# Streaming encoder step: final squares summed part by part, half of the output turned back on TensorE, first input tile loaded alone, sample tiles of the mixer turned earlier

**Trace summary.** How to read it: one execution, slowest core, us unless ns; L and a number is a source line. 1 busy time by engine, 2 the same in 40 slices (tenths; PEclk the granted TensorE clock), 3 DMA queues, 4 the chain that set the end, 5 groups by cost and what they waited for, 6 DMA issues and landing times.

```text
span 2496.6 us, 27081 instructions
## 1 busy us (share of the span) xinstructions
PE 2454.8 (98%) x11170; PEld 2003.2 (80%) x11170; DVE 1024.1 (41%) x1573; ACT 618.9 (25%) x971; POOL 199.1 (8%) x298
## 2 busy tenths in 40 slices
PE   7999999999999999999999999999999999999996
PEld 6888888888887888888888788788788788888885
DVE  5343343333445234444543423433433532344444
ACT  5121121121132223322422112112112222232221
POOL 1101001001001000000010210210210100000000
PEclk9999999999999999999999999999999999999997
DMA  5343243243243333223242432432432433322322
GB/s 200 101 121 116 76 121 116 75 122 116 76 122 113 105 97 106 75 79 110 85 146 68 137 109 68 136 109 68 137 108 68 142 118 98 110 73 83 93 68 93
DMA packets 175355, 259.85 MB, mean 104 GB/s; under 512 B 15872, under 2 KB 121920, under 8 KB 173952
## 3 DMA queue, kind: packets, MB, share of 16 engines
q1 hardware_dynamic: 143296, 173.71, 22.8%
q0 software_dynamic: 21264, 71.11, 8.5%
q10 hardware_dynamic: 10672, 13.30, 2.2%
HBM read 221.30 MB, written 36.76 MB: 103 GB/s over the span
## 4 chain that ended last, share of the span: by engine, by line
PE 98%; DVE 1%; DMA 0%; issue 0%; POOL 0%; ACTq 0%; ACT 0%; DVEq 0%; POOLq 0%
PE acc L1218 88%; PE side L1218 8%; PE osb L1412 1%; DVE HT L1208 0%; DMA Z<-in_x_t 0%; PE side L1275 0%; PE side L1375 0%; PE side L1319 0%; PE osb L1218 0%; DVE Wlo L754 0%; DVE Ss L984 0%; DVE Alo L758 0%; PE side L1349 0%; DVE st L962 0%; DVE Sp L978 0%
## 5 line engine op out<-in xcount | busy, mean ns | idle before, releaser
L1218 PE MATMUL acc<-Ahi,Whi 128*128 128x512 f32 x2048 | 815.8, 398 | 16.5 <-DVE Wlo L754 14.6
L1218 PE MATMUL acc<-Alo,Whi 128*128 128x512 f32 x2048 | 799.2, 390 | 0.0
L1218 PE MATMUL acc<-Ahi,Wlo 128*128 128x512 f32 x2048 | 798.7, 390 | 0.0
L430 ACT ACTIVATE Whi<-raw 128x1024 fp32r<-128x1024 f32 x320 | 338.9, 1059 | 1532.8 <-PE acc L1218 1518.7
L754 DVE TENSOR_TENSOR Wlo<-raw,Whi 128x1024 fp32r<-128x1024 f32 x320 | 392.2, 1226 | 783.8 <-ACT Whi L430 783.8
L1218 PEld LDWEIGHTS acc<-Ahi,Whi 128*128 128x128 f32 x2048 | 385.1, 188 | 103.7 <-DVE Wlo L754 14.6
L1218 PE MATMUL acc<-Whi,Ahi 128*128 128x512 f32 x1152 | 455.2, 395 | 0.0
L1218 PEld LDWEIGHTS acc<-Alo,Whi 128*128 128x128 f32 x2048 | 385.0, 188 | 82.3
L1218 PE MATMUL acc<-Whi,Alo 128*128 128x512 f32 x1152 | 448.6, 389 | 0.0
L1218 PE MATMUL acc<-Wlo,Ahi 128*128 128x512 f32 x1152 | 448.2, 389 | 0.0
L1218 PEld LDWEIGHTS acc<-Ahi,Wlo 128*128 128x128 f32 x2048 | 385.4, 188 | 77.3 <-issue 1.0
(11 more groups left out here) (163 smaller groups left out, 1370.8 us busy)
## 6 DMA issues: line engine op xcount, KB each, us to landing
raw<-in_w_in SPq DMA_DIRECT2D x384, 256.0 KB, 3.0
raw<-in_w_out SPq DMA_DIRECT2D x128, 256.0 KB, 3.3
raw<-in_w_pg SPq DMA_DIRECT2D x128, 256.0 KB, 3.3
Ss<-in_state_ret POOLq DMA_DIRECT2D x64, 256.0 KB, 5.2
out_new_ret_sample<-Ss POOLq DMA_DIRECT2D x64, 256.0 KB, 3.0
X<-kv_parts ACTq DMA_DIRECT2D x16, 384.0 KB, 5.4
kv_parts<-stage ACTq DMA_DIRECT2D x16, 256.0 KB, 2.4
Z<-in_x_t POOLq DMA_DIRECT2D x4, 1024.0 KB, 5.6
```

The costliest lines, as they stand in the source:

```text
L430: nc.scalar.activation(Whi[:, p % 2], raw[:, p % 2], ACT.Copy).then_inc(w_hi, 1)
L1218: return nc.tensor.matmul(out, lhsT, rhs, start=start, stop=stop)
```

**Old kernel.**

- time, median of 3 runs: 2498.5 us (2498.35 to 2498.62)
- the profiled execution's own time, its span: 2498.42 us, 2496.6 us
- TensorE busy: 2454.8 us (98%)
- VectorE, ScalarE, GpSimd busy: 1024.1, 618.9, 199.1 us
- first matmul starts: 14.64 us
- granted TensorE clock, 2440 to 2467 us: 1.00
- the same, 2467 to 2469 us, and after 2469 us: 0.61, then 0.50
- first and last store of the result issued: 2481.63 and 2491.72 us
- DMA, 2470 us to the end: 5.24 MB, about 400 GB/s while it runs
- four transposes in a row on TensorE: 0.66 us

**Reference program.**

```python
def layer(h, p_i, hist, S0, offset, ...):
    hn = rmsnorm(h, g_mix)
    z = hn @ w_in                                   # 2048 -> 6 x 1024
    u, gp, q, k, v, gr = jnp.split(z, 6, axis=-1)
    y_pool, new_hist = pool_mix(u, hist, offset, w_pool, pool_scale)
    y_pool = y_pool * silu(gp)
    o, S_new = retention(rotary(q), rotary(k) * RET_DK ** -0.5, v, S0)
    o = group_norm(o) * g_gn * silu(gr)
    h = h + concat([y_pool, o]) @ w_out             # 2048 -> 2048
    gate = sigmoid(rmsnorm(h, g_ple) @ w_pg)        # 2048 -> 2048
    h = h + gate * (p_i @ w_ple)
    return h, new_hist, S_new
...
return rmsnorm(h, g_final), new_hists, new_states   # prompt and sample
```

**Change tried.** The first group of input tiles is cut to one tile, the second too, and GpSimd waits for the first before it issues its loads. The first four sample tiles of the mixer's output product are turned at step 7 of the last gate stream instead of at its end, and two residues (tiles 10 and 11 of the order) are made in the output stream instead. In the last stream ScalarE scales tiles 0 to 7 of `HT` by the final weights; after it TensorE turns these back to tokens on partitions, and ScalarE scales them by the root of each token on the way out of PSUM, into a second result array. Tiles 8 to 15 go the old way. The matmuls of the final sums run square by square and wait for each by itself; the last additions of the residual stand between the gate products. The mean for the prompt is read straight from PSUM, and its power is taken apart from that of the sample.

```diff
-            u += [("o", l, h, 0), ("d", l, h, 0)] + [("ds", l, h, b) for b in range(4)]
+            u += [("o", l, h, 0), ("d", l, h, 0)] + ([("s", l, 1, 0)] if h == HEADS - 1 else [])
+            u += [("ds", l, h, b) for b in range(4)]
...
-        u += [("s", l, 1, 0), ("s", l, 1, 1), ("ot", l, 3, 0), ...
+        u += [("s", l, 1, 1), ("ot", l, 3, 0), ...
...
-X_GROUPS = ((0, 2), (2, 4), (4, 8), (8, 12), (12, 16))
+X_GROUPS = ((0, 1), (1, 2), (2, 4), (4, 8), (8, 12), (12, 16))
+KTOK = 8
...
         @block.gpsimd
         def _(po):
+            po.wait_ge(x_in[0], 32)
             for c in range(2, len(X_GROUPS)):
                 load_x(po, c)
...
-            rsqrt(2 * DEPTH + 1)
+            for i, cols in enumerate((slice(0, NPT), slice(NPT, NT))):
+                if i == 0:
+                    po.wait_ge(side_free, freed("sum", 2 * DEPTH))
+                else:
+                    po.wait_ge(ms_done, 2 * DEPTH + 1)
+                settle(po)
+                nc.gpsimd.tensor_tensor(rstd[:, cols], ms[:, cols], mhalf[:, cols], ALU.pow).then_inc(rstd_done, 1)
...
# ScalarE, VectorE and TensorE, last gate stream and output stream
-                    if 10 <= s:
+                    if 10 <= s < 14:
                         conv_hi(3 * l + 1, s - 4)
-                    if s == 15:
+                    if s == 7:
                         t_hi(l, 1, 0)
...
-                    for i in {3: (12,), 5: (13,), 7: (14,), 8: (15,)}.get(s, ()):
+                    for i in {1: (10,), 2: (11,), 3: (12,), 5: (13,), 7: (14,), 8: (15,)}.get(s, ()):
                         conv_hi(3 * l + 1, i)
...
# ScalarE, last stream and end
+                    if g == G_OUT - 1 and l + 1 == DEPTH and s >= 9:
+                        for k in {9: (0,), 10: (1,), 11: (2,), 12: (3,), 13: (4,), 14: (5,), 15: (6, 7)}[s]:
+                            ac.wait_ge(sq_done, 2 * DEPTH * KT + 12)
+                            nc.scalar.activation(HT[:, k], HT[:, k], ACT.Copy,
+                                                 scale=par[:, PC_FIN + k:PC_FIN + k + 1]).then_inc(g_done, 1)
...
+            ac.wait_ge(rstd_done, 2 * DEPTH + 1)
+            for i in range(2 * NPT):
+                t, part = divmod(i, 2)
+                ac.wait_ge(yt_ready, i + 1)
+                nc.scalar.activation(y_tok[t // 2][:, t % 2, part * NW:(part + 1) * NW], turned_bank(i), ACT.Copy,
+                                     scale=rstd[:, t:t + 1]).then_inc(yt_done, 1)
...
# VectorE, end
-            mean_square(2 * DEPTH)
+            evac(("sum", 2 * DEPTH), lambda bank: nc.vector.tensor_scalar(
+                ms[:, 0:NPT], bank[:, 0:NPT], 1.0 / D, EPS, ALU.mult, ALU.add))
...
-            for k in range(KT):
+            for k in range(KTOK, KT):
...
# TensorE, end
-                for t in range(NPT):
-                    for i, part in enumerate(parts):
-                        last = mm(bank[:, t:t + 1], part[:, t * P:(t + 1) * P], ones[:, 0:1],
-                                  i == 0, i == len(parts) - 1)
+                for i, part in enumerate(parts):
+                    if i:
+                        pe.wait_ge(sq_done, nn * KT + 12 + i)
+                    for t in range(NPT):
+                        last = nc.tensor.matmul(bank[:, t:t + 1], part[:, t * P:(t + 1) * P], ones[:, 0:1],
+                                                start=(i == 0 and t == 0), stop=(i == len(parts) - 1),
+                                                skip_group_check=True)
...
+            def turn_back(i):
+                t, part = divmod(i, 2)
+                bank = turned_bank(i)
...
+                for k in range(4):
+                    last = nc.tensor.transpose(bank[:, k * P:(k + 1) * P], HT[:, 4 * part + k, t * P:(t + 1) * P],
+                                               ident[:])
+                last.then_inc(yt_ready, 1)
+            for i in range(3):
+                turn_back(i)
             sums(2 * DEPTH)
+            for i in range(3, 5):
+                turn_back(i)
             rows(2 * DEPTH)
+            for i in range(5, 2 * NPT):
+                turn_back(i)
...
# SyncE, stores
-            for k in range(0, KT, 2):
-                sp.wait_ge(y_done, k + 2)
-                sp.dma_start(a["y_prompt_t"][:, k:k + 2], HT[:, k:k + 2]).then_inc(y_out, 16)
+            for i in range(NPT):
+                for k in (KTOK + 2 * i, KTOK + 2 * i + 1):
+                    sp.wait_ge(y_done, k - KTOK + 1)
+                    sp.dma_start(a["y_prompt_t"][:, k - KTOK], HT[:, k]).then_inc(y_out, 16)
+                sp.wait_ge(yt_done, 2 * i + 2)
+                sp.dma_start(a["y_prompt"][i * P:(i + 1) * P, :], y_tok[i // 2][:, i % 2]).then_inc(y_out, 16)
```

More of the change, by code:

```diff
@@ L74, in side_units @@
             u += [("k", l, h, i) for i in range(3)] + [("sc", l, h, 0), ("sc", l, h, 1)]
-            u += [("o", l, h, 0), ("d", l, h, 0)] + [("ds", l, h, b) for b in range(4)]
+            u += [("o", l, h, 0), ("d", l, h, 0)] + ([("s", l, 1, 0)] if h == HEADS - 1 else [])
+            u += [("ds", l, h, b) for b in range(4)]
             u += [("o", l, h, 1), ("d", l, h, 1), ("o", l, h, 2), ("d", l, h, 2), ("ds", l, h, 4)]
             u += [("o", l, h, 3), ("d", l, h, 3)] + [("ds", l, h, b) for b in range(5, 8)]
-        u += [("s", l, 1, 0), ("s", l, 1, 1), ("ot", l, 3, 0), ("ot", l, 3, 1), ("s", l, 1, 2), ("s", l, 1, 3)]
+        u += [("s", l, 1, 1), ("ot", l, 3, 0), ("ot", l, 3, 1), ("s", l, 1, 2), ("s", l, 1, 3)]
         u += [("s", l, 2, j) for j in range(4)]
@@ L194, in build @@
         last_sq = (qT[:, 0, 0:NP], qT[:, 1, 0:NP], kT[:, 0, 0:NP], kT[:, 1, 0:NP])
+        y_tok = [m[:].rearrange(s).rearrange("p (t n) -> p t n", t=2)
+                 for m, s in ((raw, "p a b n -> p (a b n)"), (XF, "p a n -> p (a n)"))]
         gfin_lo = cs[:].rearrange("p a n -> p (a n)")
@@ L204, in build, with turned_bank @@
         osb = psum("osb", [P, NW])
+        def turned_bank(i):
+            return (osb[:], *(acc[:, t] for t in range(NT)))[i % 6]
         kv_parts = nc.dram_tensor("kv_parts", [P, 3, NW], F32, kind="Internal").ap()
@@ L237, in build @@
         y_done, ys_first, ys_last, y_out = sem("y_done"), sem("ys_first"), sem("ys_last"), sem("y_out")
+        g_done, yt_ready, yt_done = sem("g_done"), sem("yt_ready"), sem("yt_done")
         w_in_v = a["w_in"].rearrange("l (k p) (s c) -> l p k s c", p=P, s=6)
@@ L293, in _ @@
             sp.dma_start(ys[:, D - NW:D], HS[:, D - NW:D]).then_inc(y_out, 16)
-            sp.wait_ge(y_out, 16 * (KT // 2 + 2))
+            sp.wait_ge(y_out, 16 * (KT - KTOK + NPT + 2))
         @block.gpsimd
         def _(po):
+            po.wait_ge(x_in[0], 32)
             for c in range(2, len(X_GROUPS)):
@@ L722, in _ @@
                                  accum_out=ssq[:, 3:4]).then_inc(ssq_done, 1)
+            ac.wait_ge(rstd_done, 2 * DEPTH + 1)
[4 more added lines that the diff above has]
+                                     scale=rstd[:, t:t + 1]).then_inc(yt_done, 1)
             ac.wait_ge(gmul_done, 2)
-            ac.wait_ge(rstd_done, 2 * DEPTH + 1)
+            ac.wait_ge(rstd_done, 2 * DEPTH + 2)
             nc.scalar.activation(HS[:, 0:D - NW], HS[:, 0:D - NW], ACT.Copy, scale=rstd[:, NPT:NT]).then_inc(ys_first, 1)
@@ L1123, in split_wple, with gate_ple @@
                     nc.vector.tensor_tensor(wple_lo, wple, wple_hi.bitcast(F32), ALU.subtract).then_inc(wple_low, 1)
-                def gate_ple(g):
+                def gate_ple(g, then=lambda t: None):
                     q, n = l * G_LAYER + Q_PG + g, l * G_OUT + g
@@ L1145, in gate_ple @@
                         scaled(q, t + 2, stage[:, t])
+                        then(t)
                     for t in (2, 3, 4):
                         gated_tile(t)
+                        then(t)
                 def add_ple(g):
@@ L1193, in _, with add_tile @@
                     stream(l * G_LAYER + Q_PG + g, lambda s: later_pg_jobs(s, g))
-                    gate_ple(g)
-                for t in range(NT):
+                    if g < G_OUT - 1:
+                        gate_ple(g)
+                def add_tile(t):
                     ve.wait_ge(gated, ((l + 1) * G_OUT - 1) * NT + t + 1)
@@ L1198, in _ @@
                     nc.vector.tensor_tensor(out, out, Z[:, t], ALU.add).then_inc(h_new, 1)
-            mean_square(2 * DEPTH)
-            diagonals(2 * DEPTH)
+                gate_ple(G_OUT - 1, add_tile)
+            evac(("sum", 2 * DEPTH), lambda bank: nc.vector.tensor_scalar(
+                ms[:, 0:NPT], bank[:, 0:NPT], 1.0 / D, EPS, ALU.mult, ALU.add))
+            ve.wait_ge(ssq_done, 2 * DEPTH * G_OUT + G_OUT)
+            mean(nc.vector.tensor_tensor(ssq2[:], ssq[:, 0:2], ssq[:, 2:4], ALU.add))
+            mean.wait()
+            mean(nc.vector.tensor_tensor(msum[:, NPT:NT], ssq2[:, 0:1], ssq2[:, 1:2], ALU.add))
+            mean.wait()
```

(44 more changed lines are left out.)

**Outcome.** Run time went down by 0.54%.

The changed kernel takes 2484.86 us (median of 5 runs, 2484.67 to 2485.69) against 2498.57 us before: 13.7 us less, a ratio of 0.9946 (95% interval 0.9936 to 0.9956). The forecast of 2483 us was 1.9 us low, and the time lies within its range of 2479.5 to 2487.5 us.

What follows compares the result with a forecast made beforehand. TensorE was taken to bound the kernel between its first and last stream, leaving gains at the two ends and few stops: 5 + 2.3 + 8.3 = 15.6 us, from 2498.5 to 2483 us, range 2479.5 to 2487.5 us.

Steps and rivals of the forecast that it cites:

- The end: After the last stream: earlier sums, mean read straight from the sums, and faster row broadcast move the first store about 8.3 us earlier.
- The start: Before the first matmul: one-tile first group with GpSimd's loads held lands about 5 us earlier; worth 5 us.
- strongest danger: Input tiles held back by GpSimd's wait come late, and mid-stream sample transposes block side banks: 20 us cost, 2503 us; slower 0.02.
- The mixer: Passage from last gate stream to output stream, each layer: sample tiles turned eight steps earlier remove 2.3 us of 3.1.
- The stores: Final stores: 5.24 MB at roughly 400 GB/s take 13.1 us, so doubling the producers buys nothing more.
- The first: Final sums: following the squares, only the last four matmuls remain behind the last square, about 1.3 us; 6.9 us saved.
- the second step: Row broadcast after the sums: falls from 2.06 us to about 1.1 us if the transposes keep the clock up.

**Why the total came out near the forecast, and where the forecast of the end failed.**

**What made the kernel faster.** The 13.7 us come from three places at which TensorE stood or the end waited. The end gave most, about 6.0 us: from VectorE's first read of the last stream's products to the end of the span it takes 33.6 us where it took 39.6 us. The main part of that is that the matmuls of the final sums no longer all stand behind the last square: with the old order put back into the changed kernel it took 2488.33 us instead of 2484.86 us, 3.5 us more (its executions spread over 3.2 us). The other pieces of the end were not run alone; in the traces the last square comes 0.6 us sooner, the mean read straight from PSUM saves 0.5 us, and the way from GpSimd's power to the first store 0.8 us. The start gave 4.3 us: put alone into the old kernel, the first tile loaded by itself with GpSimd's loads held behind it took 2494.11 us instead of 2498.41 us. The earlier sample transposes of the mixer gave 3.4 us, alone in the old kernel 2494.99 us. 4.3 and 3.4 us leave 6.0 us of the 13.7 us for the end, which is what the traces of the end show by themselves.

**The start** was forecast at 5 us, because the first tile had to land among all the other loads. The reason held, the size was a little high: alone in the old kernel the edit brought the landing from 9.53 to 5.29 us and the first matmul from 14.64 to 10.40 us, and the time fell by 4.3 us. In the changed kernel's trace the tile landed in 4.75 us and the first matmul came at 9.85 us, but TensorE then waited about 0.2 us for a weight tile that landed at 31.2 us, behind the held loads; that is the late load which the forecast named as its strongest danger, at a size that hardly counts. Over the five traces with both halves of this edit, the first product of the samples' output comes 4.0 to 5.0 us sooner than before. Both halves of the edit are needed: with the small groups but without GpSimd's wait the tile landed in 7.14 us and the kernel took 2487.68 us. The Trainium skill says in "DMA: Bandwidth & Descriptors", section "Rules for kernel authors", that loads issued from several engines all run on the same 16 DMA engines and interleave. By that rule a load that is wanted first is slowed by those of other queues, and the traces agree: 7.14 us with GpSimd's loads beside it, 4.75 to 5.29 us without.

**The mixer** was forecast at 2.3 of 3.1 us of waits. The mechanism held: the sample's transposes waited behind VectorE's work on the states, and eight steps earlier they do not; 1.8 us of the waits had no named releaser in the rows, and they too fell, to 0.4 us. The term was sized too low. With this part alone the waits fell by 2.7 us and the time by 3.4 us; in the traces the two passages are shorter by 1.7 us each, and what the 0.7 us beyond the listed waits are stays open.

**The stores** were forecast not to get shorter however many engines feed them, since 5.24 MB at about 400 GB/s take 13.1 us. That held. From the first store to the end it takes 15.0 us before, 15.15 us after, and 15.1 us in the changed kernel without the turned half, which as a whole took 2485.62 us, only 0.8 us more. The turned half is the largest part of the edit, and of the parts that were run it gave least.

**The end** is where the forecast failed: 8.3 us were expected, 6.0 us came. Two steps were wrong. The first was that behind the last square only four small matmuls would remain, about 1.3 us (a fifth of the 8.25 us for 20, at half clock, is 1.65 us), and that the sums would so save 6.9 us. They saved 4.9 us and ended 4.0 us behind the last square. ScalarE makes the first of the four squares only after its last gate activation, so 16 of the 20 matmuls had to start there, at 2458.08 us, and took 5.53 us: TensorE, not the squares, set their end. The second was that the transposes would keep TensorE's clock up, so that the broadcast falls to about 1.1 us. It stayed at 2.06 us. The granted clock went from 1.00 to 0.50 (2.4 to 1.2 GHz) while TensorE ran twelve transposes and then the sums, with no wait over 0.5 us.

That the clock was the larger loss is shown by giving each sum matmul 128 columns of ones instead of one, with the same transposes, order and waits: the clock stayed at 1.00, the 16 matmuls took 3.85 us, the broadcast 1.11 us, and the kernel 2482.55 us, 2.3 us less. It is the whole of the second step, but not of the first: at full clock too the sums ended 2.3 us behind the last square and not 1.3 us, because 16 matmuls and not four had to start so late. That the 2.3 us of the clock equal the gap between the 6.0 us that came and the 8.3 us that were forecast is luck: the late start was made up by gains that the forecast did not have. The squares end 0.6 us sooner, and the way from GpSimd's power to the first store is 0.8 us shorter without a faster broadcast, mainly since that store waits for one tile instead of two (0.8 us behind the broadcast instead of 1.5 us).

The Trainium skill says in "TensorE: Matmul & The Clock Gate", section "Part 4: PE-mode transpose", that the full clock does not engage for transposes. That would have spoken against the second step from the start, and the trace agrees in so far as the clock fell behind the transposes. But they were neither needed for the fall nor enough for it: with the turned half taken out, so that no transposes ran there, the clock fell too (0.50 from 2458 to 2462 us, there behind a wait of 1.7 us), and with the wider sums behind the same transposes it did not fall.

The forecast total was nearer than its parts, which is luck as well: the end came out 2.3 us smaller, the start 0.7 us smaller and the mixer 1.1 us larger.

**What to carry to other kernels.**

Work that hangs on a last result pays when it can run piece by piece as the inputs come, but look at which engine makes the first piece, not only the last: here the pieces came late and together, and the consumer was the limit again. At a tail, read the granted clock stretch by stretch, and price small matmuls at the clock that they will have there, not at that of the stream before; here 128 moving columns instead of one kept the clock up and saved 2.3 us. For the first load of a kernel, both its own size and what runs beside it on other queues count; here each was worth about 2 us of landing time.

**What the runs showed of the hardware that was not expected.**

TensorE lost half its clock without standing still. In the changed kernel it was busy 3.92 of 4.00 us from 2458 to 2462 us, and the granted clock of that stretch was 0.71, then 0.50; before the change it had fallen to 0.61 and 0.50 after a wait of 4.68 us. With one column per sum matmul the records of the sums take 0.25 us at full clock and 0.35 us at half; with 128 columns they take 0.275 us at full clock, so at this size the wider matmul costs next to nothing and the clock is worth far more.

At the start the granted clock of the records does not tell the speed. The stretches of the changed kernel (columns as above):

```profile
9.80:14.60 4.80, 4.75 (x11) 3.78 (x12) 2.86 (x5) 2.87 (x5) 4.80 (x10) 1.00 0.91 299
...
18.00:22.00 4.00, 4.00 (x19) 3.34 (x18) 1.01 (x2) 1.02 (x2) 0.00 (x0) 1.00 1.04 365
```

Both say 1.00, yet 11 matmuls fill 4.8 us in the first and 19 fill 4.0 us in the second. A weight load takes 0.33 us in the first, as it does at half clock at the end of the kernel, and 0.19 us once the stream runs fast. The kernel before shows the same behind its own first matmul, so an earlier start shifts this slow stretch and does not remove it.
